# Reordering the attention stage of a two-layer decoder kernel, cutting two weight loads into pieces, and transposing the second layer's normed rows by DMA with their norm weight applied on Pool

## The chip, the cores and the metric

The kernel runs on the 8 cores of one Trainium2 chip, one core per prompt of the batch, with no communication between cores. The metric is device microseconds of the slowest core.

## What is computed

The reference is one inference step of two residual layers over 8 prompts of 2048 tokens and 128 single-token samples, model width 1024. Each core takes one prompt and 16 samples.

```
h  = rmsnorm(x) * g0
[q k v g a_low hb gate_b gate_c z_b] = h @ w_in_a
o  = gated linear attention (4 heads, chunks, running state S), rmsnorm per head, * silu(g)
y  = gate_b * dwconv3(gate_c * hb) * silu(z_b)
x1 = x + [o, y] @ w_out_a
h1 = rmsnorm(x1) * g1
u  = a * sigmoid(a_gate)          # a, a_gate, z = h1 @ w_in_c + b_in_c
y2 = silu(layernorm(dwconv31(u) + b_dw)) * silu(z)
out = rmsnorm(x1 + y2 @ w_out_c + b_out_c)
```

The weights of the two norms, `g0` and `g1`, act along the model width. The matmuls of both layers want the normed rows transposed, model width on the partitions, so that the weight is then one number per partition and block of 128 columns of the width.

## The kernel before, in words

It has three stages on each core. **P1** (to about 262 us) norms and transposes the rows and runs the short convolution branch. **P2** (262 to 668 us) is the attention, in 16 tiles of 128 tokens. **C** (668 us to the end) is the second layer: for `c` of 8 channel blocks, five projection pieces `b` (`pe_cproj`, L971), then the width-31 convolution of block `c - 1` as four pairs `y`, then the `z` projection, the layer norm and the output projection.

All engines have written-out instruction streams with semaphores. TensorE's order in a tile `t` of P2 is `pe_P2` (L898), ScalarE's `act_P2`, VectorE's `dve_P2`. TensorE begins a tile with the low-rank gate code of tile t + 1 (`pe_low`, L717), the scores of tile t (`pe_sc`, L773), the eight transposes of the normed second-layer rows of tile t - 2 (`pe_h1`, L856), and the gate logits of t + 1 (`pe_la`, L727), which need VectorE's `dve_low` of the code (L1522). Then, in the first eight tiles, one half of the samples' state work (`pe_state`, L880 and L891). Then `pe_o` (L787, L789), which needs `dve_sc` (L1540), `pe_ds` (L798), the projection `v0` of t + 1, `pe_b` (L733, which needs ScalarE's Ln, L1169), projections `q`, `g0`, the second half of the state work, `k`, `g1`, `v1`, all at L755, and the output projection of the tile (L823, L831).

ScalarE begins a tile with `act_x1(t - 1)`: the squares of the finished rows, which it writes into `xn1` as scratch (L1245), then Ln and Exp for the reciprocal root (L1247, L1249). Then `act_front1` (Exp and Ln of the gate, L1166 and L1169), `act_v` (L1183), `act_front2` (L1175 to L1178), `act_onorm` (L1202 to L1209), in the first eight tiles two casts of the samples' states (`act_cast`, L1236), `act_S` (L1194), and the gates' Silu (`act_g`, L1225).

VectorE makes the normed rows (`dve_xn1`, L1595) in the next tile, and after TensorE's transposes takes them out of PSUM times `g1` into `hT` (`dve_h1`, L1608). There is one `xn1` buffer. SyncE (SP) stores the finished rows to HBM (`sp_x1`, L420) and loads the next rows (`sp_x`, L412). Pool loads and stores the samples' states (L569, L598; each load waits until the store from its buffer has landed), adds the output bias to the rows of tiles 8 to 15 (`pool_xb`, L626), loads `Wab` (L618) and in C builds the convolution's weights, 64 groups `g` (L640), eight at a time as the convolution frees them. Behind group 31 it issues the eight loads `Wz` (L647), behind group 47 the one 2 MB load `Woc` (L651).

PSUM banks in P2 are handed out in rotation over five banks, in the order of the calls of `r5`: an accumulation may begin only when the one five places before it in that order has been read out. So `v1` of t + 1 needs the bank that `g0` had in the first eight tiles (between them stand two `pd`, `k` and `g1`), and `g0` needs that of `v0`.

In C, SP stores `u` of block `c` to HBM (L474), waits for it to land, reloads it regrouped as `X` (L479, eight DMAs), loads rows for the end (L491) and stores the convolution's result (L499), in that order.

## Time and profile before

| | |
|---|---|
| median of 3 runs | 979.86 us (979.64 to 981.11) |
| the profiled execution's own time | 981.23 us |
| its span, slowest core (core 0) | 980.1 us |
| spans of the 8 cores | 963.5 to 980.1 us |
| PE busy | 886.8 us (90%) |
| DVE, ACT, POOL busy | 534.1, 459.5, 231.7 us |
| HBM read and written | 109.42 MB, 40.57 MB |

PE is TensorE, DVE VectorE, ACT ScalarE, POOL GpSimd, SP SyncE. A busy share is an average over stages. The words in brackets behind a timeline row give the idle time just before it and the engine or transfer that ended it.

### The profile page before, as it was taken

The numbers are of one execution on the slowest core, as the hardware profiler recorded it, in microseconds if no ns is written. First come the engines' busy times: TensorE is split into PE (matmuls) and PEld (weight loads), VectorE is DVE, ScalarE is ACT, GpSimd is POOL, SyncE is SP. The second block draws the span as 40 slices with busy tenths as digits, with TensorE's granted clock in tenths as the row PEclk, the third lists the DMA queues.
The fourth block names the chain that finished last, engine by engine and source line by source line (L and its number), as shares of the span: only waits on it lengthen the run. The fifth ranks groups of instructions, "written<-read, shape, count | busy, mean of one in ns | idle before, by whom it ended". The sixth has DMA issues, their size and how long they took to land.

```text
span 980.1 us, 17802 instructions; the slowest of 8 cores (963.5 to 980.1 us)
## 1 busy us (share of the span) xinstructions
PE 886.8 (90%) x5635; PEld 479.4 (49%) x5695; DVE 534.1 (54%) x980; ACT 459.5 (47%) x941; POOL 231.7 (24%) x230
## 2 busy tenths in 40 slices
PE   1899999999789899999999999989999969998995
PEld 1555555555444444444444444445555636554542
DVE  3677656565536455555544444444344533447887
ACT  4554222222246456556555555542333413665673
POOL 2000100000111222222101111223545736725440
PEclk9999999999989999999999999999999989999998
DMA  8991399500044433333301111195365884554385
GB/s 232 237 178 27 41 174 169 91 1 1 26 107 137 140 130 130 130 129 130 108 22 44 43 45 44 44 181 153 110 214 141 204 203 159 154 136 141 88 309 218
DMA packets 64727, 121.73 MB, mean 124 GB/s; under 512 B 6767, under 2 KB 41087, under 8 KB 63453
## 3 DMA queue, kind: packets, MB, share of 16 engines
q1 hardware_dynamic: 51357, 75.76, 24.3%
q0 software_dynamic: 13280, 44.83, 22.6%
q8 instruction: 49, 0.80, 0.3%
q14 instruction: 41, 0.34, 0.1%
HBM read 109.42 MB, written 40.57 MB: 153 GB/s over the span
## 4 chain that ended last, share of the span: by engine, by line
PE 67%; ACT 11%; DMA 8%; issue 6%; DVE 5%; SPq 2%; POOL 1%; ACTq 0%; DVEq 0%; POOLq 0%; another core or an unknown queue 0%
PE ps L696 19%; PE ps L755 12%; PE ps L983 8%; PE ps L1030 5%; PE ps L823 5%; PE ps L831 5%; PE ps L1054 4%; DMA glas<-sb_s0r 2%; PE ps L998 2%; DMA sb_cc<-ud 2%; DMA sb_rr<-x 2%; DMA ud<-sb_cc 2%; ACT sb_rr L1134 1%; ACT L1247 1%; ACT sb_xn L1245 1%
## 5 line engine op out<-in xcount | busy, mean ns | idle before, releaser
L696 PE MATMUL ps<-sb_hT,sb_Wsc 128*128 128x416 bf16 (+1 forms) x1280 | 226.2, 340 | 1.2 <-DVE sb_hT L1454 1.2
L755 PE MATMUL ps<-sb_rr,sb_hT 128*128 128x512 bf16 x747 | 174.5, 385 | 1.3 <-issue 0.3
L696 PEld LDWEIGHTS ps<-sb_hT,sb_Wsc 128*128 128x128 bf16 x1280 | 125.7, 98 | 100.4 <-issue 4.1
L755 PEld LDWEIGHTS ps<-sb_rr,sb_hT 128*128 128x128 bf16 x768 | 75.1, 99 | 86.5 <-issue 7.4
L983 PE MATMUL ps<-sb_hT,sb_rr 128*128 128x416 bf16 (+1 forms) x640 | 113.0, 338 | 0.7 <-DVE sb_cc L1722 0.7
L640 POOL TENSOR_TENSOR sb_cc<-sb_cc 128x640 bf16<-128x640 f32 x64 | 79.3, 1275 | 67.7 <-PE ps L998 67.6
L983 PEld LDWEIGHTS ps<-sb_hT,sb_rr 128*128 128x128 bf16 x640 | 62.0, 98 | 49.4 <-issue 0.8
L569 POOL DMA_DIRECT2D sb_s0r<-sgla x32 | 22.6, 708 | 236.1 <-DVE sb_yT L1493 140.8
L1245 ACT ACTIVATE sb_xn<-sb_xt 128x1024 bf16<-128x1024 f32 x16 | 16.9, 1056 | 118.8 <-PE ps L856 100.7
L1722 DVE SCALAR_TENSOR_TENSOR sb_cc<-ps,sb_smalls,sb_cc 128x416 bf16<-128x416 f32 (+1 forms) x40 | 37.8, 948 | 51.6 <-ACT sb_cc L1367 51.5
L823 PE MATMUL ps<-sb_Wob,sb_yT 128*128 128x512 bf16 x252 | 61.9, 387 | 0.2
L1367 ACT ACTIVATE sb_cc<-ps,sb_smalls 128x416 f32<-128x416 f32 (+1 forms) x40 | 24.2, 604 | 78.5 <-PE ps L983 78.5
L831 PE MATMUL ps<-sb_rr,sb_omTf 128*128 128x512 bf16 x245 | 57.3, 380 | 0.6
L1586 DVE TENSOR_TENSOR sb_xt<-ps,sb_xt 128x512 f32<-128x512 f32 x32 | 22.1, 692 | 62.5 <-PE ps L831 62.5
L1030 PE MATMUL ps<-sb_hT,sb_rr 128*128 128x512 bf16 x249 | 55.5, 379 | 0.6 <-issue 0.3
L1148 ACT ACTIVATE sb_szb<-ps 128x416 f32<-128x416 f32 (+1 forms) x40 | 20.6, 514 | 74.5 <-PE ps L696 74.5
L1479 DVE SCALAR_TENSOR_TENSOR sb_tb<-sb_ub,sb_smalls,sb_tb 128x416 f32<-128x416 f32 (+1 forms) x40 | 25.8, 645 | 48.9 <-ACT sb_tb L1150 48.9
L998 PE MATMUL ps<-sb_cc 128*128 128x256 bf16 x320 | 42.3, 283 | 8.6 <-DMA sb_cc<-ud 8.6
L626 POOL TENSOR_TENSOR sb_xt<-sb_xt,sb_s0r 128x512 f32<-128x512 f32 x14 | 17.5, 1265 | 135.4 <-DVE sb_xn L1595 135.4
L1146 ACT COPY sb_rr<-ps 128x416 f32<-128x416 f32 (+1 forms) x40 | 20.0, 500 | 60.4 <-PE ps L696 57.4
L1054 PE MATMUL ps<-sb_rr,sb_cc 128*128 128x512 bf16 x187 | 43.0, 390 | 3.4 <-POOL sb_cc L669 2.7
L1556 DVE SCALAR_TENSOR_TENSOR sb_Ut<-sb_Ut,sb_dec,ps 128x256 f32<-128x256 f32 x60 | 26.0, 477 | 31.9 <-PE ps L798 31.7
(258 smaller groups left out, 1371.6 us busy)
## 6 DMA issues: line engine op xcount, KB each, us to landing
sb_rr<-x SPq DMA_DIRECT2D x16, 512.0 KB, 17.6
sb_xt<-x SPq DMA_DIRECT2D x16, 512.0 KB, 3.7
sb_s0r<-sgla POOLq DMA_DIRECT2D x32, 256.0 KB, 3.0
glas<-sb_s0r POOLq DMA_DIRECT2D x32, 256.0 KB, 3.0
x1d<-sb_xt SPq DMA_DIRECT2D x16, 512.0 KB, 2.6
yd<-sb_cc SPq DMA_DIRECT2D x64, 128.0 KB, 4.1
sb_cc<-yd SPq DMA_DIRECT2D x32, 256.0 KB, 4.2
sb_Wsc<-w_sc POOLq DMA_DIRECT2D x7, 1024.0 KB, 30.5
```

Source lines behind the costliest of these rows:

```text
L640: pool.tensor_tensor(out=Wcv[g % 8].rearrange("k m (p c) -> k (m p) c", p=8), in0=eye16.rearrange("k (o c) -> k o c", o=1).broadcast_to([1 ...
L696: mm = pe.matmul(bk(key)[:, :n], Wsc[c % 5][:, g, kc, :], hT[:, kc, 416 * b:416 * b + n], start=(kc == 0), stop=(kc == 7))
L755: mm = pe.matmul(bk((nm, t))[:nt(t), :], hT[:, kc, col0(t):col0(t) + nt(t)], WG[nm][:, kc, :], start=(kc == 0), stop=(kc == 7))
L823: pe.matmul(bk(key)[:], yT[:, c, col0(t):col0(t) + 128], Wob[:, c, n * 512:(n + 1) * 512], start=(c == 0), stop=False)
L831: mm = pe.matmul(bk(key)[:], omTf[:, kc * 128:(kc + 1) * 128], Wot[:, kc, n * 512:(n + 1) * 512], start=False, stop=(kc == 7))
L983: mm = pe.matmul(bk(key)[:, :n], Wab[c][:, kc, g, :], hT[:, kc, 416 * b:416 * b + n], start=(kc == 0), stop=(kc == 7))
L998: mm = pe.matmul(bk(key)[:, 256 * i:256 * (i + 1)], Wcv[g % 8][:, m, :], X[c % 2][:, g % 8, 4 - m:260 - m], start=(m == 0), stop=(m == 4))
L1030: mm = pe.matmul(bk(key)[:], Wz[:, c, kc, :], hT[:, kc, 1024 * h + 512 * j:1024 * h + 512 * (j + 1)], start=(kc == 0), stop=(kc == 7))
L1054: mm = pe.matmul(bk(key)[:], ycT[b][:, c, 128 * p:128 * (p + 1)], Woc[:, c, n * 512:(n + 1) * 512], start=(c == 0), stop=(c == 7))
L1245: act.activation(out=xn1[:], in_=xt[t % 2][:], func=AF.Square, accum_out=ssq1[:, t:t + 1]).then_inc(S("act_ssq1"), 1)
L1556: ins = dve.scalar_tensor_tensor(out=Ut[:, h, :], in0=Ut[:, h, :], scalar=dec[(t - 1) % 3][:, h:h + 1], in1=pd, op0=ALU.mult, op1=ALU.add)
L1722: dve.scalar_tensor_tensor(out=uc[c % 2][:, :, 52 * b:52 * b + np_ // 8], in0=pa[:, :np_].rearrange("k (n p) -> k p n", p=8), scalar=bias, ...
```

## The change

- TensorE no longer transposes the second layer's rows, except those of the samples, and VectorE no longer takes them out of PSUM. In their place SP issues one DMA transpose per tile from `xn1` into `hT`, and Pool multiplies that part of `hT` by `g1` in place. The bank rotation loses its 16 places `h1`. ScalarE's reuse of `xn1` and TensorE's projections in C wait on the new semaphores.
- In P2 `low` of tile t + 2 and `sc` of tile t + 1 move from the head of a tile to between the two halves of the last output projection of the tile before; VectorE's parts move with them.
- On ScalarE `front1` moves ahead of `x1`, and the two state casts ahead of `onorm`.
- In C the loads of `Wz` are issued one behind each of the groups 16 to 23, and `Woc` in eight pieces behind every fourth group from 27 to 55. Of the row loads `xo` the second to the seventh are spread otherwise over the blocks: 1 in block 4, then two in each of blocks 5, 6 and 7, where before it was two in each of 4, 5 and 6 and the last in 7.
- Near the end the samples' reciprocal root is computed on ScalarE two rows earlier.

```diff
@@ PSUM rotation, each tile
-        if nx:
-            r5(("a", t + 1))
-        r5(("sc", t))
-        if t >= 2:
-            r5(("h1", t - 2))
...
         r5(("out1", t))
+        if t < 14:
+            r5(("a", t + 2))
+        if nx:
+            r5(("sc", t + 1))
@@ SP
+    def sp_h1(t):
+        sp.wait_ge(S("dve_xn1"), t + 1)
+        sp.dma_start_transpose(out=hT[:, :, t * 128:(t + 1) * 128], in_=xn1[:]).then_inc(S("h1_in"), 16)
...
         for t in range(15):
+            sp_h1(t)
             sp_x1(t)
...
         sp.dma_start(out=phase, in_=D["c_phase"]).then_inc(S("phase_in"), 16)
+        sp_h1(15)
         sp.wait_ge(S("out_glap"), 16)
         sp.dma_start(out=bobc, in_=D["bobc"]).then_inc(S("bobc_in"), 16)
...
-                for q in range(max(0, 2 * c - 7), min(8, 2 * c - 5)):
+                for q in ((0,), (1,), (2, 3), (4, 5), (6, 7))[c - 3] if c >= 3 else ():
@@ Pool
             if j < 28:
                 pool_s0(j + 4)
+            if j % 4 == 3 and j > 3:
+                pool_h1(j // 4 - 1)
+        pool_h1(7)
...
         for t in range(8, 13):
             pool_xb(t)
+            pool_h1(t)
...
+    def pool_h1(t):
+        pool.wait_ge(S("h1_in"), 16 * (t + 1))
+        cols = hT[:, :, t * 128:(t + 1) * 128]
+        pool.tensor_tensor(out=cols, in0=cols, in1=sm["g1T"].rearrange("p (k o) -> p k o", o=1).broadcast_to([128, 8, 128]), op=ALU.mult).then_inc(S("pool_h1"), 1)
...
     def pool_C():
+        pool_h1(15)
         pool.wait_ge(S("bobc_in"), 16)
         pool_xb(15)
...
-            if g == 31:
+            if g == 15:
                 pool.wait_ge(*is_full(("g0", 15)))
                 pool.wait_ge(*is_full(("g1", 15)))
-                for c in range(8):
-                    pool.dma_start(out=Wz[:, c], in_=D["w_z"][c]).then_inc(S("wz_in"), 16)
-            if g == 47:
                 for n in range(2):
                     pool.wait_ge(*is_full(("out%d" % n, 15)))
-                pool.dma_start(out=Woc, in_=D["w_oc"]).then_inc(S("woc_in"), 16)
+            if 16 <= g < 24:
+                pool.dma_start(out=Wz[:, g - 16], in_=D["w_z"][g - 16]).then_inc(S("wz_in"), 16)
+            if 24 <= g < 56 and g % 4 == 3:
+                pool.dma_start(out=Woc[:, g // 4 - 6], in_=D["w_oc"][:, g // 4 - 6]).then_inc(S("woc_in"), 16)
@@ TensorE
         for t in range(16):
-            if nx:
-                pe_low(t + 1)
-            pe_sc(t)
-            if t >= 2:
-                pe_h1(t - 2)
             if nx:
                 pe_la(t + 1)
...
             pe_out_o(t, 0)
+            if t < 14:
+                pe_low(t + 2)
+            if nx:
+                pe_sc(t + 1)
             pe_out_o(t, 1)
...
             for t in XTILES[b]:
-                pe.wait_ge(*is_read(("h1", t)))
+                if t < 16:
+                    pe.wait_ge(S("pool_h1"), t + 1)
...
-                if c == 0 and b in (0, 2):
-                    pe_h1(14 + b // 2)
                 pe_cproj(c, b)
@@ ScalarE
         if t > 0:
-            act.wait_ge(*is_full(("h1", t - 1)))
+            act.wait_ge(S("h1_in"), 16 * t)
...
         for t in range(16):
+            if nx:
+                act_front1(t + 1)
             if t > 0:
                 act_x1(t - 1)
...
-                act_front1(t + 1)
                 act_v(t + 1, 0)
                 act_front2(t + 1)
+            if t < 8:
+                act_cast(4 * t + 2)
+                act_cast(4 * t + 3)
             act_onorm(t)
-            if t < 8:
-                act_cast(4 * t + 2)
-                act_cast(4 * t + 3)
             act_S(t, 0)
@@ VectorE
         for t in range(16):
-            if nx:
-                dve_low(t + 1)
-            dve_sc(t)
-            if t >= 2:
-                dve_h1(t - 2)
...
             dve_out(t, 0)
+            if t < 14:
+                dve_low(t + 2)
+            if nx:
+                dve_sc(t + 1)
             dve_out(t, 1)
```

## Rows read from the trace of the kernel before

**Rows 1.** Spans and granted clock of the cores.
```profile
core 0: 980.1 us, clock 0.977
core 2: 963.5 us, clock 0.986
```
**Rows 2.** TensorE's waits on core 0: total us, times, longest us.
```profile
PE ps L998 <- DMA sb_cc<-ud: 8.6, 1, 8.6
PE ps L891 <- ACT sb_snr L1236: 8.0, 8, 3.2
...
PE ps L812 <- DVE sb_om L1564: 3.5, 1, 3.5
```
**Rows 3.** Timeline of TensorE, head of tile 11: start us, us, instructions.
```profile
554.84 0.61 PE L856 MATMUL ps<-sb_identb,sb_xn 128*128 128x128 bf16 x8
555.75 0.38 PE L727 MATMUL ps<-sb_wgu,sb_aaug 128*128 128x512 bf16 x1 [0.31 <-DVE sb_aaug L1522]
556.67 0.27 PE L787 MATMUL ps<-sb_vbf,sb_scm 128*128 128x256 bf16 x1 [0.54 <-DVE sb_scm L1540]
...
557.76 1.89 PE L755 MATMUL ps<-sb_rr,sb_hT 128*128 128x512 bf16 x8
560.17 0.38 PE L733 MATMUL ps<-sb_la,sb_trib 128*128 128x512 bf16 x1 [0.52 <-ACT sb_la L1169]
```
**Rows 4.** Timelines of VectorE in tile 11 and TensorE in tile 5.
```profile
555.42 0.68 DVE L1540 TENSOR_TENSOR sb_scm<-ps,sb_trib 128x512 bf16<-128x512 f32 x1
...
412.30 0.61 PE L856 MATMUL ps<-sb_identb,sb_xn 128*128 128x128 bf16 x8
...
423.06 5.35 PE L755 MATMUL ps<-sb_rr,sb_hT 128*128 128x512 bf16 x23
```
**Rows 5.** Timeline of ScalarE in tile 5.
```profile
413.00 1.06 ACT L1245 ACTIVATE sb_xn<-sb_xt 128x1024 bf16<-128x1024 f32 x1 [7.18 <-PE ps L856]
...
416.02 0.58 ACT L1166 ACTIVATE ps<-ps 128x512 f32<-128x512 f32 x1
...
417.68 0.58 ACT L1183 CAST sb_vbf<-ps 128x512 bf16<-128x512 f32 x1 [0.30 <-PE ps L755]
...
421.45 1.14 ACT L1236 CAST sb_snr<-sb_s0r 128x512 bf16<-128x512 f32 x2
422.49 1.70 ACT L1194 ACTIVATE sb_Sbf<-sb_Ut,sb_dec 128x256 bf16<-128x256 f32 x4
...
425.50 0.60 ACT L1225 ACTIVATE sb_sghr<-ps 128x512 f32<-128x512 f32 x1
```
**Rows 6.** Timeline of ScalarE, a table load ahead of `front1`'s first Exp.
```profile
269.40 1.28 ACT L1166 ACT_TABLE_LOAD   x1 [6.70 <-PE ps L725]
```
**Rows 7.** Timeline of ScalarE in tile 1, the second state cast.
```profile
322.86 0.62 ACT L1236 CAST sb_snr<-sb_s0r 128x512 bf16<-128x512 f32 x1 [2.46 <-DMA sb_s0r<-sgla]
```
**Rows 8.** DMA issues: KB each, median us from issue to landing.
```profile
sb_s0r<-sgla POOLq DMA_DIRECT2D x32, 256.0 KB, 3.0
...
sb_cc<-yd SPq DMA_DIRECT2D x32, 256.0 KB, 4.2
```
**Rows 9.** Timelines of VectorE, TensorE and Pool at the start of C.
```profile
672.43 0.75 DVE L1595 TENSOR_SCALAR sb_xn<-sb_xt,sb_rstd 128x1024 bf16<-128x1024 f32 x1 [1.69 <-ACT sb_rstd L1249]
...
675.45 6.80 PE L983 MATMUL ps<-sb_hT,sb_rr 128*128 128x416 bf16 x38 [0.67 <-DVE sb_cc L1722]
...
677.96 2.49 POOL L626 TENSOR_TENSOR sb_xt<-sb_xt,sb_rr 128x512 f32<-128x512 f32 x2 [20.47 <-DMA sb_rr<-bobc]
```
**Rows 10.** Chain of work that ended last, in order of time, in C.
```profile
759.97 10.91 DMA ud<-sb_cc
...
789.31 16.38 DMA sb_cc<-ud
806.15 2.29 PE ps L998 x10
```
**Rows 11.** Timeline of Pool in C, the `Woc` load.
```profile
788.78 0.60 POOL L651 DMA_DIRECT2D sb_rr<-w_oc  x1
```

More of the change, by code:

```diff
@@ L325, in build_nc @@
         r5(("out1", t))
+        if t < 14:
+            r5(("a", t + 2))
+        if nx:
+            r5(("sc", t + 1))
     for st in range(9):
         for b in range(5):
-            if st == 0 and b == 0:
-                U.take(("h1", 14), 4)
-            if st == 0 and b == 2:
-                U.take(("h1", 15), 5)
             if st < 8:
@@ L845, in pe_out_s, with pe_h1 @@
         mm.then_inc(*fills(key))
-    def pe_h1(ti):
-        src = oms if ti == 16 else xn1
-        if ti == 16:
-            pe.wait_ge(S("dve_xns"), 1)
-        else:
-            pe.wait_ge(S("dve_xn1"), ti + 1)
-        pe.wait_ge(*is_free(("h1", ti)))
-        tv = bkb(("h1", ti))
-        for kc in range(2 if ti == 16 else 8):
-            mm = pe.transpose(tv[:, kc * 128:(kc + 1) * 128], src[:, kc * 128:(kc + 1) * 128], identb[:])
-        mm.then_inc(*fills(("h1", ti)))
+    def pe_h1():
+        pe.wait_ge(S("dve_xns"), 1)
+        pe.wait_ge(*is_free(("h1", 16)))
+        for kc in range(2):
+            mm = pe.transpose(bkb(("h1", 16))[:, kc * 128:(kc + 1) * 128], oms[:, kc * 128:(kc + 1) * 128], identb[:])
+        mm.then_inc(*fills(("h1", 16)))
     def pe_xq(i):
```

42 lines of the change are left out of this document (22 added, 20 removed).

## The prediction

> **What bounds the kernel now.** I read the cores first. The slowest core has 980.1 us and a core that is hardly disturbed 963.5 us, at clocks of 0.977 and 0.986 [rows 1], so some of the slowest core's time is its own. Then TensorE's waits, since TensorE is busy for 90% of the span: on the slowest core the largest single wait, 8.6 us, is for `X` in C; the waits of the state matmuls for the casts come to 8.0 us in eight tiles; and the last tile of P2 has 3.5 us for `om` [rows 2]. Then one tile of P2 in order of time. In tile 11 TensorE spends 5.33 us from the start of the `h1` transposes (554.84) to the start of `b` (560.17), with three gaps in it: for the gate code, for the masked scores, for ScalarE's Ln [rows 3]. So in P2 TensorE is bound by short round trips to VectorE and ScalarE, and in C the slowest core is bound by a transfer.
>
> **The change part by part: P2 from tile 8 on.** What has to be issued in those 5.33 us without the transposes: `la`, one matmul of 512 columns, 0.22; `o` and `ds0`, 1.09 (556.67 to 557.76); `v0`, eight matmuls at 0.216, 1.73 [rows 3]. That is 3.04 us, so 2.3 us are there to be had: 0.4 of transposes and 1.9 of gaps and of their fill. The edit moves `low` and `sc` ahead of the last half of the output projection, which issues for 1.73 us. VectorE has in that time `out0`, `low` and `sc`; `sc` takes 0.68 [rows 4], `out0` is as wide, `low` a quarter of it, so 1.6 us or so, the length of the cover, and with `sc` done the `la` matmul has nothing to wait for; I cost both at nothing. If the cover were gone, the two gaps of 0.31 and 0.54 would be back.
>
> The Ln is another matter. ScalarE now does `front1` first, but a table load stands in it: in the one place where the trace has `front1` directly behind a Silu, the load begins only when the matmul's result is there and takes 1.28 us [rows 6]. So Ln is done at 0.42 (the `la` matmul and its semaphore) + 1.28 + 1.36 (`front1`, 416.02 to 417.38, the end of the work before the 0.30 of idle time ahead of `v0`) = 3.06 us behind the start of `la` [rows 5, 6], and TensorE wants it at 3.04: some 0.1 left. Then ScalarE does `x1` without a table load, 3.02 - 1.28 = 1.74, and the copy of `v0`, 0.58, so it is through at 5.38; `g0`, which takes the bank of `v0`, is wanted at 3.04 + 2.27 = 5.3 (`b` and `bl` 0.32, `ds1` 0.22, `q` 1.73) [rows 5]. Again some 0.1 to 0.2. I take 2.0 us saved in each of the seven tiles 8 to 14: 14.0 us. The bounds are nothing saved beyond the transposes (0.4 a tile) and all 2.3.
>
> **Tiles 0 to 7.** Here ScalarE is late. The start of `h1` to the start of `v1` takes 412.30 to 426.5 (423.06 plus 16 matmuls), 14.2 us [rows 4]; less 2.3 TensorE would be at `v1` after 11.9. But `v1` takes the bank of `g0`, and that is read by a Silu at the end of ScalarE's chain: 0.42 + 1.28 + 1.36 + 1.74 (as above) + 3.77 (`v0`, `front2`, `onorm`: 417.68 to 421.45) + 1.04 (casts) + 3.01 (`S` and the Silu's table, 422.49 to 425.50) + 0.60 = 13.2 us, 13.3 with the semaphore [rows 5, 6]. So a new wait of 1.4 us of TensorE for ScalarE stands before `v1`, and the tile saves 14.2 - 13.3 = 0.9 us. The wait of the state matmuls, 8.0 us in total [rows 2], goes into that: it is gone, but `v1`'s wait is there in its place. In tile 1 the cast waits for a state load by 322.86 [rows 7], and `onorm` (2.3 us) is now queued behind it. `g0` is then read at 323.4 + 2.3 + 3.0 + 0.6 = 329.3, where TensorE would be at `v1` at 322.86 + 0.76 + 0.33 + 3.46 = 327.4: 1.8 us lost. Seven tiles by 0.9 less 1.8 is 4.5 us. Bounds: 0 and 8 times 2.3.
>
> **The last tile** has no `v`, `q` or `k`, and ScalarE's chain from `x1` to the Silu sets its length, as the wait of 3.5 us for `om` shows [rows 2]; none of that chain is shortened, so I cost it at nothing saved.
>
> **The transposes on SP, Pool's multiplications.** No row shows a DMA transpose. A transfer of 256 KB, as many bytes, lands after 3.0 or 4.2 us [rows 8]; the 64 KB pieces of `X` landed up to 16.4 us after their issue when the queues were full [rows 10]. I take 4 to 5 us, nearest the transfer of the same size on the same queue. Below nothing is excluded, since what it replaces is already counted. In tiles 0 to 14 who waits is ScalarE's next `x1`, which overwrites `xn1`, some 16 us later in the later tiles and 19 in the first eight; Pool's multiplication, which I put at 2.5 us for 1024 columns by the two of 512 at 677.96 [rows 9], is wanted only in C. On SP the store of the finished rows is queued behind the transpose and its wait: some 8 us later, and the next load of that buffer after it, still over a tile ahead of its use. On Pool the state loads stand behind it: it comes after the fourth load of a tile, where Pool has idle time. All of this I cost at nothing, covered by those 16 us.
>
> Tile 15 is the exception. `xn1` is done at 673.18; the transpose is queued on SP behind `wtap`, and ahead of `bobc`, which landed at 677.9 [rows 9]. So the transpose lands at about 678, Pool is through by 680.7, and TensorE, which goes on at 675.45 with 32 matmuls of pieces 2 and 3 at 0.176, wants it at 681.1: 0.3 us as price. `bobc` and Pool's next work are some 3 us later, against 4 to 5 us until the first convolution. The end of the first two pieces was bound by ScalarE's `x1`, not by `h1`, so nothing is saved there. At the upper bound, 16.4 us, the transpose lands at 689.7 and TensorE stands 11 us.
>
> What speaks against moving a transpose to the DMAs is the Trainium skill, page "VectorE: DVE Perf Modes", section "The three transpose paths": 390 ns on TensorE and 1309 ns on the DMA for a block of 128 by 128. Eight such blocks in a row would be an estimated 10.5 us by that page, and the sum would be 956 us instead of 951.
>
> **The loads in C.** On the slowest core `u` of block 4 took 10.9 us to land and `X` of block 5 16.4 us; the 2 MB `Woc` had been issued at 788.78, at the same moment as that `X` [rows 10, 11]. TensorE stood 8.6 us, and then its first two groups of ten matmuls took 2.3 us each, at the lower clock, where ten matmuls of the same 256 columns issue in 1.1 [rows 3, 10]. That is 2.1 to 2.4 us more. In pieces, 0.5 MB of `Woc` goes to a block instead of 2 MB at once, and `Wz` comes in block 2, which has no row loads. I take 10.7 us saved (8.6 + 2.1), less the 0.3 above. Bounds: nothing, and 10.9. The other row loads and the samples' root near the end sit beside work that is not waited for.
>
> **Sum.** 14.0 + 4.5 + 10.7 - 0.3 = 28.9 us. The profiled execution's own time of 981.23 us becomes 952.3; the median of the runs is 1.4 us below that execution, so 951.0.
>
> **The rivals.**
> *ScalarE does not hold up the first tiles* (0.08): if the table load runs in the idle time ahead of `front1`, the chain is 1.28 us shorter and the tiles save 2.1; 7 x 1.2 + 1.5 more, 941 us. For it: ScalarE is idle for over 7 us there [rows 5]. Against it: the load behind the wait [rows 6].
> *The transpose is moved block by block* (0.13): it lands halfway between 4.2 and 16.4, after 10.3 us, at 683.6; Pool is through at 686.1, and TensorE loses 5.0 us more before piece 4. 956 us. By that rule of the page above it would be this one.
> *The congestion moves on* (0.10): with two row loads and two pieces of `Woc` in each of blocks 5 and 6, `X` is late there as before, and the 10.7 us stay: 962 us. For it: the queues were full for two blocks, not only behind `Woc` [rows 10].
> *Slower* (0.07): the transposes land after more than the 16 to 19 us between `xn1` and the next `x1`. Then ScalarE, and behind it `v0`, `front2` and TensorE, wait in every tile. It decides from about 19 us: 2.5 x 7 in the later tiles and 14 at the start of C take back the 28.9. At 25 us it is 8.5 x 7 + 6 x 7 + 20, some 120 us against 29 saved: 1070 us. For it: if the pieces are as small as 32 bytes the number of packets is 8192. Against it: the plain transfers of this size at 3 to 4 us.
> *It does not do what it says* (0.02): each gap of TensorE comes back at a bank that ScalarE holds, and the congestion stays, 979 us.
>
> **How the numbers follow.** The forecast has 0.60, and 951 us with 946 to 957 as its own range. The range reaches from 943, where half of the first rival's gain is in, to 963, which takes in the second and third. Outside are the first rival and the last two, 0.17. Faster by over 0.2% (2 us, about what a measurement can tell here) is 0.60 + 0.13 + 0.10 + 0.08 = 0.91, within it 0.02, slower 0.07.
>
> **What would show it.** In the changed profile: `la` and the first `o` of a tile without idle time before them; in tiles 0 to 7 a wait of 1 to 2 us at L755 for ScalarE's Silu and none at the state matmuls; the ScalarE table load at the head of `front1`; tile 11 about 2 us shorter, tile 5 about 0.9; the last transpose landing near 5 us behind `xn1` and piece 4 of block 0 with no or a small wait for Pool; no wait for `X` above 1 to 2 us on any core. The prediction is wrong if ScalarE waits for a transpose, if a wait for `X` over 3 us is left, or if the first eight tiles shrink as much as the later ones.

## The result, and the profile after

After: 967.84 us as the median of three runs (962.95 to 970.04), before: 979.86. The ratio is 0.9865, with an interval of 0.9836 to 0.9895. (Executions in which one die ran at a much lower clock are left out of every time and ratio here, so that some kernels have few runs.) In a second timing on another chip it was 0.9879 [0.9850, 0.9908]. So the kernel is 1.2 to 1.4% faster: some 12 us, where I had forecast 28.9, and 968 us lie outside my range of 943 to 963. The profiled execution took 962.95 us, so the trace shows the fastest of the three.

Cores after, span and granted clock of TensorE, to be held against [rows 1]:

```profile
core 0: 959.2 us, clock 0.983
...
core 2: 961.0 us, clock 0.984
...
core 5: 961.8 us, clock 0.981
```

The slowest core gained 18 us, core 0 gained 21, but core 2, which was hardly disturbed before, gained 2.5. Whatever the change saved on every core in P2 must have been lost again somewhere on core 2.

**P2.** Timeline of TensorE on core 0, the heads of tiles 10 to 12 (tile 11 begins at 542.14), against [rows 3], and of ScalarE beside it (start us, us, instruction, idle time before it and what ended it):

```profile
520.98 0.38 PE L742 MATMUL ps<-sb_wgu,sb_aaug 128*128 128x512 bf16 x1
...
542.14 0.38 PE L742 MATMUL ps<-sb_wgu,sb_aaug 128*128 128x512 bf16 x1
542.36 0.27 PE L802 MATMUL ps<-sb_vbf,sb_scm 128*128 128x256 bf16 x1
...
543.45 1.89 PE L770 MATMUL ps<-sb_rr,sb_hT 128*128 128x512 bf16 x8
545.54 0.38 PE L748 MATMUL ps<-sb_la,sb_trib 128*128 128x512 bf16 x1 [0.20 <-issue]
...
565.03 0.38 PE L742 MATMUL ps<-sb_wgu,sb_aaug 128*128 128x512 bf16 x1
```
```profile
542.60 1.28 ACT L1178 ACT_TABLE_LOAD   x1 [7.97 <-PE ps L742]
543.90 0.58 ACT L1178 ACTIVATE ps<-ps 128x512 f32<-128x512 f32 x1
```

`la` and `o` have no idle time before them, 0.20 us is left before `b`, and the table load stands behind the result of `la`, as forecast. From `la` to `la` tile 10 takes 21.16 us (520.98 to 542.14) instead of 22.85, and tile 11 takes 22.89 (542.14 to 565.03) instead of 24.82: 1.7 and 1.9 us saved, 2.0 forecast. Tile 5 takes 23.56 (407.44 to 431.00) instead of 24.31 (413.54 to 437.85), 0.75 against 0.9. The first matmul of C's projection starts on core 0 at 649.57 instead of 668.55, so 19.0 us earlier, where my terms add up to 18.5; the median over the eight cores is 16.7 (665.0 to 648.3).

The sum hides two misses that cancel. TensorE on core 0, before and then after, at `la` of tiles 2 and 8 and at the wait for `om` in the last tile (`la` of tile 0 starts at 287.54 and 287.53):

```profile
340.26 0.38 PE L727 MATMUL ps<-sb_wgu,sb_aaug 128*128 128x512 bf16 x1 [0.64 <-DVE sb_aaug L1522]
486.11 0.38 PE L727 MATMUL ps<-sb_wgu,sb_aaug 128*128 128x512 bf16 x1 [0.31 <-DVE sb_aaug L1522]
...
660.79 0.61 PE L812 MATMUL ps<-sb_identb,sb_om 128*128 128x128 bf16 x8 [3.47 <-DVE sb_om L1564]
```
```profile
336.48 0.38 PE L742 MATMUL ps<-sb_wgu,sb_aaug 128*128 128x512 bf16 x1
478.11 0.38 PE L742 MATMUL ps<-sb_wgu,sb_aaug 128*128 128x512 bf16 x1
...
641.33 1.01 PE L827 MATMUL ps<-sb_identb,sb_om 128*128 128x128 bf16 x8 [5.42 <-DVE sb_om L1578]
```

Tiles 0 to 7 save 8.0 us together, where I had 4.5: tile 1, from 311.69 to 340.26 before and from 310.26 to 336.48 after, saves 2.35 us instead of losing 1.8, since the cast that had waited for a state load until 322.86 now waits only until 319.83. From tile 8 to the start of C it is 11.0 us, where I had 14.0: in the last tile the wait for `om` grows from 3.5 to 5.4 us, on every core.

Two waits sit in tile 5. Timeline of TensorE on core 0:

```profile
408.55 0.39 PE L890 MATMUL ps<-sb_vS,sb_kms 32*128 32x256 bf16 x4 [0.73 <-DVE sb_xt L1600]
420.92 1.89 PE L770 MATMUL ps<-sb_rr,sb_hT 128*128 128x512 bf16 x7 [0.52 <-ACT sb_sghr L1237]
```

The second is `v1` behind `g0`'s Silu, forecast at 1.4 us; the first, the state matmul behind VectorE's `out1`, I had not seen. Together they are 1.25.

**The start of C**, on core 5, the slowest. Timelines of Pool, SP, ScalarE, and TensorE:

```profile
628.11 3.24 POOL L625 DMA_DIRECT2D sb_rr<-w_ab  x6
...
633.99 1.70 SPq L412 DMA_TRANSPOSE sb_hT<-sb_xn  x1
...
653.43 1.06 ACT L1257 ACTIVATE sb_xn<-sb_xt 128x1024 bf16<-128x1024 f32 x1 [13.98 <-DMA sb_hT<-sb_xn]
...
659.66 5.59 PE L997 MATMUL ps<-sb_hT,sb_rr 128*128 128x416 bf16 x22 [4.87 <-DVE sb_cc L1733]
```

And all 16 transposes of that core (the durations are those of SP's issue):

```profile
L412 SPq DMA_TRANSPOSE sb_hT<-sb_xn x16: 1222/1265/2997, 318.7 to 657.5; - x16
...
  ACT sb_xn L1257: 14.0, 1
...
DMA to landing us min/median/max: 3.0/3.7/19.4
```

The median is 3.7 us (on core 0: 3.1), where I took 4 to 5. One takes 19.4: that of tile 14, issued at 633.99, 2.6 us behind the last of six pieces of `Wab` that Pool issued within 3.2 us (3 MB). ScalarE stands 14.0 us for it, since its last `x1` writes its squares into `xn1`, the source of that transpose. Then `xn1` of tile 15, `u` of the first piece and with it TensorE are late: 4.87 us of idle time where [rows 9] have 0.67. Not all of that is the late transpose: core 7, where it lands after 14.6 us, still has 1.55 us there.

**The blocks of C**, on the same core. Timelines of VectorE, Pool and TensorE in block 5:

```profile
752.91 0.97 DVE L1733 SCALAR_TENSOR_TENSOR sb_cc<-ps,sb_smalls,sb_cc 128x416 bf16<-128x416 f32 x1 [3.27 <-ACT sb_cc L1380]
753.79 4.65 DVE L1758 TENSOR_TENSOR sb_cc<-sb_cc 128x480 f32<-128x480 f32 x1
754.95 0.59 POOL L666 DMA_DIRECT2D sb_rr<-w_oc  x1
755.56 2.35 POOL L645 TENSOR_TENSOR sb_rr<-sb_rr 128x1024 f32<-128x1024 f32 x1
...
759.12 0.94 DVE L1733 SCALAR_TENSOR_TENSOR sb_cc<-ps,sb_smalls,sb_cc 128x416 bf16<-128x416 f32 x1
759.98 0.66 DVE L1758 TENSOR_TENSOR sb_cc<-sb_cc 128x480 f32<-128x480 f32 x1
760.21 5.68 PE L997 MATMUL ps<-sb_hT,sb_rr 128*128 128x416 bf16 x32 [2.61 <-DVE sb_cc L1733]
...
782.83 7.11 PE L997 MATMUL ps<-sb_hT,sb_rr 128*128 128x416 bf16 x32 [2.58 <-DVE sb_cc L1733]
```

This is the loss that every core has. L1758 is VectorE's product of the samples' taps, 0.66 us at 759.98 and 4.65 at 753.79. The long one ends at 758.44, half a microsecond behind Pool's addition to a row (757.91). Until then the next `u` (L1733) cannot start, and TensorE, which needs its bank, stands 2.6 us. The same comes 22.6 us later, and there 32 matmuls take 7.11 us instead of 5.68. No core waits for `X` any more. In the kernel before, core 2 in the same block:

```profile
761.50 1.11 DVE L1747 TENSOR_TENSOR sb_cc<-sb_cc 128x480 f32<-128x480 f32 x1
762.05 2.77 POOL L631 TENSOR_TENSOR sb_rr<-sb_rr 128x1024 f32<-128x1024 f32 x1
```

There VectorE got in after 0.5 us, and it was Pool's addition that took longer (2.77 us against 2.35). The product with its 0.65 us was in the trace before the change, and so was Pool's work beside it; I never costed the one against the other.

On core 0, for which I have both kernels: P2 gave 19.0; in C 10.9 us went (8.6 for `X`, 2.3 of slow matmuls behind it), and in their place came 2.60 + 2.59 for VectorE, 1.65 of slow matmuls behind the second, and 2.2 at the start (2.85 us of idle time instead of 0.67). That leaves 1.9 of my 10.4. The slow matmuls go with a lower granted clock: 0.50 of full speed, the level of 1.2 GHz, from 806 to 811 us before, behind the 8.6 us in which TensorE stood, and a mean of 0.77 from 780 to 787 us after, behind the second wait for VectorE.

### The profile page after: what moved, and what is told of

It reads as the page before. It is cut to its first block, busy times and chain, and to the rows that moved or that the text cites. A ratio compares the mean times of both kernels' runs of the same rounds, so it can differ in the third digit from the quotient of the medians.

```text
span 961.8 us, 17613 instructions; the slowest of 8 cores (953.8 to 961.8 us)
## 1 busy us (share of the span) xinstructions
PE 880.7 (92%) x5567; PEld 469.3 (49%) x5567; DVE 527.5 (55%) x964; ACT 457.7 (48%) x941; POOL 267.7 (28%) x253
## 4 chain that ended last, share of the span: by engine, by line
PE 71%; ACT 10%; DVE 7%; DMA 6%; issue 5%; POOL 1%; DVEq 0%; ACTq 0%; SPq 0%; POOLq 0%
PE ps L711 19%; PE ps L770 12%; PE ps L997 10%; PE ps L1044 6%; PE ps L846 5%; PE ps L838 5%; PE ps L1068 4%; PE ps L1012 3%; DMA glas<-sb_s0r 2%; DMA sb_hT<-sb_xn 2%; DMA sb_rr<-x 2%; ACT sb_rr L1146 1%; ACT sb_Sbf L1206 1%; DVE sb_cc L1758 1%; ACT L1237 1%
## 5 line engine op out<-in xcount | busy, mean ns | idle before, releaser
L997 PE MATMUL ps<-sb_hT,sb_rr 128*128 128x416 bf16 (+1 forms) x640 | 116.4, 344 | 10.1 <-DVE sb_cc L1733 10.1
L770 PEld LDWEIGHTS ps<-sb_rr,sb_hT 128*128 128x128 bf16 x768 | 73.6, 98 | 92.4 <-issue 13.8
L997 PEld LDWEIGHTS ps<-sb_hT,sb_rr 128*128 128x128 bf16 x640 | 62.8, 99 | 61.9 <-issue 14.6
L1733 DVE SCALAR_TENSOR_TENSOR sb_cc<-ps,sb_smalls,sb_cc 128x416 bf16<-128x416 f32 (+1 forms) x40 | 37.8, 947 | 54.2 <-ACT sb_cc L1380 54.2
L1380 ACT ACTIVATE sb_cc<-ps,sb_smalls 128x416 f32<-128x416 f32 (+1 forms) x40 | 24.1, 605 | 87.1 <-PE ps L997 87.1
L846 PE MATMUL ps<-sb_rr,sb_omTf 128*128 128x512 bf16 x256 | 60.6, 380 | 0.0
L633 POOL TENSOR_TENSOR sb_hT<-sb_hT,sb_smalls 128x1024 bf16<-128x1024 bf16 x16 | 30.4, 1901 | 54.8 <-DMA sb_hT<-sb_xn 54.7
L684 POOL TENSOR_TENSOR sb_cc<-sb_cc 128x512 bf16<-128x512 f32 x24 | 33.0, 1379 | 45.0 <-ACT sb_cc L1347 43.9
L1578 DVE SCALAR_TENSOR_TENSOR sb_om<-ps,sb_rso,sb_sghr 128x256 bf16<-128x256 f32 x64 | 26.8, 478 | 29.1 <-ACT sb_sghr L1237 29.1
```

The source lines that it names most:

```text
L633: pool.tensor_tensor(out=cols, in0=cols, in1=sm["g1T"].rearrange("p (k o) -> p k o", o=1).broadcast_to([128, 8, 128]), op=ALU.mult).then_i ...
L684: pool.tensor_tensor(out=ycT[b][:, c, :], in0=sl[k % 2], in1=szc[u % 10][:, 512 * (b % 2):512 * (b % 2 + 1)], op=ALU.mult).then_inc(S("poo ...
L770: mm = pe.matmul(bk((nm, t))[:nt(t), :], hT[:, kc, col0(t):col0(t) + nt(t)], WG[nm][:, kc, :], start=(kc == 0), stop=(kc == 7))
L846: mm = pe.matmul(bk(key)[:], omTf[:, kc * 128:(kc + 1) * 128], Wot[:, kc, n * 512:(n + 1) * 512], start=False, stop=(kc == 7))
L997: mm = pe.matmul(bk(key)[:, :n], Wab[c][:, kc, g, :], hT[:, kc, 416 * b:416 * b + n], start=(kc == 0), stop=(kc == 7))
L1733: dve.scalar_tensor_tensor(out=uc[c % 2][:, :, 52 * b:52 * b + np_ // 8], in0=pa[:, :np_].rearrange("k (n p) -> k p n", p=8), scalar=bias, ...
```

## The experiments

The theory after the trace: (A) VectorE's product is kept out while Pool works without a gap, and Pool's run in a block has become longer; (C) the transpose of tile 14 is late because of the `Wab` pieces ahead of it. Rivals: (B) `u` is late because of the DMA queues or ScalarE; (D) a DMA transpose is slow beside any other traffic; and, for the kernels with one part alone, (E) the held product comes with the new order of P2 and not with the loads. For P2, F is that the gain comes from the gaps that the order closes, G that the order works only with the transposes gone.

### The product moved: taps_late

```diff
-                if 3 <= c < 7 and b < 2:
-                    dve_taps_s(2 * c - 6 + b)
+                if 3 <= c < 7 and 2 <= b < 4:
+                    dve_taps_s(2 * c - 8 + b)
```

> Changed kernel, with VectorE's two products of the samples' taps in each of blocks 3 to 6 put behind the third and fourth piece of the block instead of the first and second. Theory A (VectorE's product, 0.65 us when alone, is held while Pool's weightings and the row's addition run, and takes 4.66 us in blocks 5 and 6, so the first u of the block is late and TensorE waits): all eight products take 0.65 to 1.3 us, the two waits of 2.6 us of TensorE for VectorE are gone, and with the slower matmuls behind them (7.33 us instead of 5.68 for 32) the time falls by 5 to 8.5 us, to a ratio of about 0.978 to 0.981 to the kernel before. Theory B (u is late because of what the DMA queues or ScalarE do in these blocks): the waits stay, ratio 0.986 as for the changed kernel.

959.71 us as the median, ratio 0.9809 [0.9777, 0.9841]. All eight products take 0.65 to 0.66 us. On core 5, block 6 (VectorE):

```profile
771.59 0.65 DVE L1758 TENSOR_TENSOR sb_cc<-sb_cc 128x480 f32<-128x480 f32 x1
774.10 0.66 DVE L1758 TENSOR_TENSOR sb_cc<-sb_cc 128x480 f32<-128x480 f32 x1
```

Both waits of 2.6 us are gone on all eight cores; that of the start of C stays (7.7 us on core 0). A holds, and is worth 0.56 to 0.70 points against the two timings of the changed kernel, 5.5 to 7 us; the interval touches that of the first timing (0.9841 and 0.9836) and lies clear of the second. The same instructions run on the same data; only the moment is another.

The shape of the conflict agrees with the Trainium skill, page "SBUF — State Buffer", section "SBUF: two separate sides": a VectorE operation with two SBUF inputs and a GpSimd operation that reads SBUF exclude each other by a lock, for the whole instruction. L1733 and L1742, which read PSUM and SBUF, kept their 0.95 and 0.69 us all along. But the product here was kept out for more than one instruction of Pool.

### What keeps VectorE out: woc_early

```diff
-            if 24 <= g < 56 and g % 4 == 3:
+            if 24 <= g < 56 and g % 4 == 1:
```

> Changed kernel, with each piece of Woc issued two weightings earlier on Pool, so that no DMA issue stands between the last weighting of a block and the addition to the row. Under theory A it tells what holds VectorE: if it is let in only where Pool has a gap or a DMA issue, the product of 4.66 us is still 3.5 to 4.6 us or longer; if the DMA issue just ahead of the addition is what keeps it out, the product takes 1.1 to 1.7 us as in the kernel before, where the addition to the row in block 5 follows the weightings directly, and TensorE's waits of 2.6 us are gone.

One run: 968.16 us. On core 1 TensorE's waits for VectorE in C are now four, 7.5 us in all; the product takes 4.60 to 4.64 us in blocks 5 and 6 on the cores read, and 2.3 to 2.4 in block 4 (1.73 before this edit). So the DMA issue just ahead of the addition is not what keeps it out. Why it was let in after 0.5 us in the kernel before, with the same addition behind the same weightings, is open; that the length of Pool's run decides is argued, not shown.

### The last pieces of Wab later: wab_late

```diff
             if c == 4:
                 pool.wait_ge(*is_full(("v0", 15)))
                 pool.wait_ge(*is_full(("v1", 15)))
+                pool_xb(14)
+                pool_h1(14)
             pool.dma_start(out=Wab[c], in_=D["w_ab"][c]).then_inc(S("wab_in%d" % c), 16)
-        pool_xb(14)
-        pool_h1(14)
```

> Changed kernel, with the last four of the eight pieces of Wab issued by Pool behind the multiplication of tile 14 instead of ahead of it. Theory C (the transpose of tile 14 takes 17.7 us to land since six pieces of Wab, 3 MB, were issued within 3.3 us just ahead of it, and ScalarE's last x1, which overwrites its source, waits 12.3 us for it): it lands in 6 to 10 us, ScalarE's wait shrinks to 4 us or less, TensorE's idle time at the start of C (2.9 to 5.2 us by core, and the lower clock behind it) is gone, and the time falls by 4 to 6 us, ratio 0.980 to 0.983. Rival D (a DMA transpose alone is slow when it meets any other traffic, here the stores of the last rows and of the state): it still lands after 15 us or more, and nothing changes, ratio 0.986.

Two runs, 967.88 and 975.09 us, too few for an interval, and no gain. ScalarE and TensorE, on core 5 and core 3:

```profile
650.49 1.06 ACT L1257 ACTIVATE sb_xn<-sb_xt 128x1024 bf16<-128x1024 f32 x1 [10.75 <-DVE sb_xt L1600]
```
```profile
655.55 5.79 PE L997 MATMUL ps<-sb_hT,sb_rr 128*128 128x416 bf16 x32 [1.55 <-DVE sb_cc L1733]
...
668.26 18.35 PE L997 MATMUL ps<-sb_hT,sb_rr 128*128 128x400 bf16 x96 [6.92 <-POOL sb_hT L633]
```

The mechanism of C holds: ScalarE now waits for VectorE's residual and no longer for a transpose, and TensorE has 1.55 us ahead of the third piece instead of 4.87. But the four pieces meet the next transpose, that of tile 15, whose issue took SP 4.84 us on core 0 instead of 1.24; TensorE waits up to 6.9 us for Pool's multiplication of it (3.3 us or more on four of the eight cores). The loss has moved by one transpose.

### Both: taps_wab

> Both edits together, the products of the taps behind the third and fourth piece and the last four pieces of Wab behind the multiplication of tile 14. If theories A and C hold, the gains add up, since they lie in different stretches: 9 to 14 us less than the changed kernel, ratio 0.972 to 0.977, some 950 to 955 us, and no wait of TensorE over 2.7 us in C. If neither holds: 0.986.

961.62 us, 0.9829 [0.9791, 0.9867], not better than the moved product alone. TensorE waits 1.1 to 4.5 us for Pool's last multiplication on seven of the eight cores. I was wrong that the gains add up: the second edit only traded.

### Wab in block 1: wab_block1

The product moved, and the last four pieces issued behind every second weighting of block 1:

```diff
+            if 8 <= g < 16 and g % 2 == 0:
+                pool.dma_start(out=Wab[g // 2], in_=D["w_ab"][g // 2]).then_inc(S("wab_in%d" % (g // 2)), 16)
```

> Changed kernel with the products of the taps behind the third and fourth piece, and the last four pieces of Wab issued in block 1 of C, one after every second weighting, instead of ahead of the multiplication of tile 14. In the run that had them behind that multiplication the transpose of tile 14 no longer held up ScalarE, but the last transpose came late and TensorE waited 3.3 to 4.5 us for Pool's last multiplication. If these pieces were what made both late: no wait of TensorE over 1 us for Pool's multiplication or for VectorE at the start of C on any core, and 952 to 957 us, ratio 0.970 to 0.976. If what is left of the traffic (the first four pieces, the state's store, the taps' weights) is enough to make a transpose late: a wait of 3 us or more stays, ratio 0.978 to 0.983.

967.81 us, 0.9875 [0.9857, 0.9892]: all of the moved product's gain is lost again. The start of C is clean (1.55 us), but the pieces meet `X`. TensorE's waits on core 0, and the wait itself:

```profile
PE ps L1014 <- DMA sb_cc<-ud: 10.2, 2, 6.7
```
```profile
705.62 2.29 PE L1014 MATMUL ps<-sb_cc 128*128 128x256 bf16 x10 [6.70 <-DMA sb_cc<-ud]
```

Neither of the two outcomes that I had written down: the start was mended, and the price came 50 us later. SP's eight stores of `y`, which take 4.6 us to issue at that place in the changed kernel, took 14.8 us there.

### Each part of the change alone

`loads_alone` is the kernel before with the changed loads in C (row loads, `Wz`, `Woc`); `order_alone` the kernel before with the attention's new order, the transposes of `xn1` kept on TensorE at the head of a tile; `transp_alone` the kernel before with the transposes and Pool's multiplication alone.

> Kernel before with the loads in C of the changed kernel alone (Wz, Woc in pieces, row loads spread). Theory A: the wait for X on the slowest core (8.6 us and 2.1 us of slow clock) goes, but the DMA issues between Pool's weightings stretch Pool's run in each block by 0.6 us a piece, so VectorE's product in blocks 5 and 6 is held for up to 4.7 us and TensorE waits 2.6 us twice on every core; the slowest core gains 2 to 6 us (ratio 0.994 to 0.998) and a core that was not disturbed gets 5 to 8 us longer. Rival E (the held product comes only with the changed order of P2, by another phase of the engines): no product over 1.8 us, no such waits, gain 8 to 11 us, ratio 0.989 to 0.992.

> Kernel before with the attention's new order alone: low and sc ahead of the last half of the output projection, front1 ahead of x1, the casts ahead of the head norm; the transposes of the normed rows stay on TensorE, at the head of a tile ahead of la, and so does VectorE's weighting. Theory F (the 19 us of P2 come from the gaps that the order closes, 1.9 us a tile, and only 0.4 us a tile from the transposes): the first matmul of C's projection comes 10 to 14 us earlier than before and the time falls by as much, ratio 0.986 to 0.990. Rival G (the order works only with the transposes gone, since VectorE's weighting of 1024 columns then stands in the round trip at the head of the tile): 0 to 5 us, ratio 0.995 to 1.0.

> Kernel before with the transposes on the DMA and the weighting on Pool alone; order and loads of before. Theory F: TensorE loses only 0.4 us of transposes a tile, and the gaps for VectorE and ScalarE grow where the transposes filled them: P2 2 to 6 us shorter, and 3 to 6 us are lost at the start of C by the late transpose of tile 14; ratio 0.996 to 1.004. Rival G: P2 is 10 us or more shorter, ratio below 0.993.

| kernel | ratio to before | first matmul of C, median over cores |
|---|---|---|
| loads_alone | 1.0037 [1.0018, 1.0055] | 664.1 |
| transp_alone | 1.0091 [1.0068, 1.0113] | 664.7 |
| order_alone | 0.9883 [0.9852, 0.9913] | 656.7 |
| the whole change | 0.9865 [0.9836, 0.9895] | 648.3 |
| before | 1 | 665.0 |

Two of three parts make the kernel slower by themselves, and the whole change is not told apart from the order alone. TensorE's waits in `loads_alone`, core 3:

```profile
PE ps L983 <- DVE sb_cc L1722: 5.8, 3, 2.6
...
PE ps L998 <- DMA sb_cc<-ud: 4.2, 1, 4.2
```

The waits of 2.6 us are there without the new order, on all eight cores, so the loads bring them (against rival E); and `X` is still late on four cores, by 2.5 to 5.3 us. So these loads alone do not take the wait for `X` away. The kernel is slower than before, not 2 to 6 us faster: my 10.7 us were wrong in sign for this part alone.

In `transp_alone` TensorE's wait for the gate code, 0.63 us ahead of `la` in a first tile before, is 1.08: it has grown by the 0.45 that the transposes filled. Timeline of TensorE on core 0, and its waits on core 6:

```profile
406.80 0.38 PE L741 MATMUL ps<-sb_wgu,sb_aaug 128*128 128x512 bf16 x1 [1.08 <-DVE sb_aaug L1531]
...
431.19 0.38 PE L741 MATMUL ps<-sb_wgu,sb_aaug 128*128 128x512 bf16 x1 [1.08 <-DVE sb_aaug L1531]
```
```profile
PE ps L1008 <- DMA sb_cc<-ud: 10.2, 2, 8.4
PE ps L993 <- DVE sb_cc L1725: 8.7, 1, 8.7
```

The tile takes 24.39 us instead of 24.31. The transposes win nothing while TensorE waits at that place, and cost up to 8.7 us at the start of C.

In `order_alone` the tile from `la` at 410.70 to `la` at 434.57 takes 23.87 us, 0.44 less than before; tile 10 takes 21.99, 0.86 less. P2 gains 8.3 us by the median, not the 10 to 14 expected. With the transposes as well it is 16.7. So the two parts of P2 need each other: moving the transposes alone gives 0.3 us, and on top of the order another 8.4. That this is because the order removes the wait into which the transposes had fitted is argued from the 0.45 us above.

### The old loads in the changed kernel, and a bar: after_old_loads, after_again

> The changed kernel itself, as the bar for the three others on the same chip: ratio 0.984 to 0.989 by its first timing (0.9865).

> Changed kernel with the loads in C of the kernel before (Wz in one go at the end of block 3, Woc as one load at the end of block 5, rows as before); the attention's order and the transposes as changed. If the new loads cost here what they cost alone (1.0037 against the kernel before, by VectorE's held product on every core against X on some): 2 to 5 us faster than the changed kernel, no wait of TensorE for VectorE of 2.6 us in blocks 5 and 6, and a wait of 5 us or more for X on some cores instead. If they gain what I forecast (10.7 us): 8 to 11 us slower than it.

0.9879 [0.9850, 0.9908] for the changed kernel itself, 0.9894 [0.9872, 0.9916] with the old loads: not told apart. But the traces differ much. With the old loads the fastest core takes 945.1 us, and three of the eight wait over 6 us for `X`; core 5:

```profile
PE ps L1012 <- DMA sb_cc<-ud: 9.1, 1, 9.1
```

With the new loads no core has that, every core has the two waits of 2.6 us, and the fastest core takes 953.9. The loads gave the slowest core what they took from all. I had expected a gain of 2 to 5 us or a loss of 8 to 11; neither came.

### The loads and the product in the kernel before: loads_taps

> Kernel before with the loads in C of the changed kernel and the products of the taps behind the third and fourth piece; order and transposes as before. Theory A: the held product (4.6 us) was what made the loads alone slower (1.0037); without it TensorE's two waits of 2.6 us are gone and the time is 5 to 8 us less than with the loads alone, ratio 0.995 to 0.999. If moreover X is not late on any core, as I had forecast for these loads: ratio 0.988 to 0.991. If it is late on some core as with the loads alone (4 to 5 us): 0.995 or more.

One run, 978.53 us, beside 980.97 and 981.16 of the kernel before: 0.997. No wait of 2.6 us for VectorE on any core, but `X` is late, by 3.0 to 6.8 us on the six cores read (all but 2 and 3). The two effects of the loads are separate; with one run the size stays open.

### The casts: casts_back

ScalarE's two casts behind the head norm again.

> Changed kernel with ScalarE's two casts of a tile behind the head norm again, as before. By my working of tiles 0 to 7, ScalarE's chain up to g0's Silu is the same length in either order, so the wait of v1 and that of the state matmuls are one wait in two places: the state matmuls wait about 1 us a tile again, v1's wait (0.5 us a tile) is gone or smaller, tile 1 no longer loses 1.9, and the first matmul of C's projection moves by less than 3 us either way. If the order of the casts is a gain by itself, it comes 5 us or more later.

Only cores 0 to 5 are read. The wait of the state matmuls is back, on core 1:

```profile
PE ps L901 <- ACT sb_snr L1248: 7.0, 8, 1.1
```

`v1`'s wait is no longer among the largest, and the first matmul of C comes at 647.5 to 651.4. It is one wait in two places, as expected; the order of the casts is worth under 1 us by the medians.

### Loads where nothing waits: tuned, tuned_pe, tuned2, tuned2_pe, tuned3

All of them have the product moved and issue Pool's loads of C at the ends of the blocks, where Pool is idle, and not between weightings. `tuned2` in short (a is a piece of `Wab`, z of `Wz`, o of `Woc`; one tuple per block):

```diff
-            if 16 <= g < 24:
-                pool.dma_start(out=Wz[:, g - 16], in_=D["w_z"][g - 16]).then_inc(S("wz_in"), 16)
-            if 24 <= g < 56 and g % 4 == 3:
-                pool.dma_start(out=Woc[:, g // 4 - 6], in_=D["w_oc"][:, g // 4 - 6]).then_inc(S("woc_in"), 16)
+            for kind, i in LATE[g // 8] if g % 8 == 7 else ():
...
+    LATE = ((), (("a", 4),), (("a", 5), ("z", 0)), (("a", 6), ("z", 1), ("z", 2)), (("a", 7), ("z", 3), ("z", 4)),
+            (("z", 5), ("z", 6), ("z", 7), ("o", 0)), (), tuple(("o", i) for i in range(1, 8)))
```

> Changed kernel with the products of the taps behind the third and fourth piece, and every load that Pool issues in C moved into the 9 us in which Pool is idle at the end of a block: the last four pieces of Wab one a block in blocks 0 to 3, Wz in blocks 2 to 4, Woc in blocks 5 to 7. If the time that is lost in C goes to transfers that meet X, the transposes or the taps' weights, and to VectorE's held product, then all of it goes: no wait of TensorE for X over 1 us on any core, none of 2.6 us for VectorE, at the start of C at most 1.6 us, and 948 to 955 us, ratio 0.967 to 0.974. If the queues are simply too full in C wherever the loads stand: a wait of 3 us or more for X stays on the slowest core, ratio 0.978 to 0.985.

> The same loads and taps, with the attention's new order, but the transposes on TensorE and the weighting on VectorE as in the kernel before. If the transposes on the DMA bring their 0.4 us of TensorE a tile and little else: 5 to 8 us more than the kernel above, ratio 0.974 to 0.981. If they bring nothing: the same as the kernel above. If they cost more at the start of C than they bring: less than it.

`tuned` has one run, 962.18 us, and `tuned_pe` two, 962.16 and 963.85 us, 0.9816 [0.9774, 0.9858]. In the trace of `tuned` the waits of 2.6 us for VectorE are gone, but `X` is late by 2.6 to 4.7 us on four cores at the first convolutions (683 us), where a piece of `Wab` issued at 674.5 met it, and by 2.7 and 4.8 us on two cores behind the three pieces of `Woc` at 798. `tuned2` has no load in these two blocks.

> Changed kernel, products of the taps behind the third and fourth piece, Pool's loads in C at the ends of blocks only, and now none in block 0 (where a piece of Wab at 674.5 met X, and TensorE waited 2.6 to 4.8 us at the first convolutions) and none in block 6 (where 768 KB of Woc at 798 met the last X, 2.7 to 4.8 us): the last four pieces of Wab in blocks 1 to 4, Wz in blocks 2 to 5, all but one piece of Woc behind block 7. If single loads that meet X are the whole of what is left: no wait for X over 1.5 us, 948 to 954 us, ratio 0.967 to 0.973. If X is late wherever its own traffic (stores of y, ud) is: a wait of 2 us or more stays on the slowest core, and 955 to 962 us, ratio 0.974 to 0.982.

> The same as the kernel above but with the transposes on TensorE and the weighting on VectorE. In the traces the first matmul of C's projection came 16.7 us earlier with order and transposes together, 8.3 us with the order alone and 0.3 us with the transposes alone (medians over the cores), so the transposes are worth 8 us once the order is changed, less what the last of them costs at the start of C. If that is nothing in this kernel: 6 to 9 us more than the kernel above, ratio 0.975 to 0.980. If it is the 3 us that were seen: 3 to 5 us more.

0.9788 [0.9761, 0.9816] for `tuned2` and 0.9861 [0.9837, 0.9885] for `tuned2_pe`, beside 0.9879 for the changed kernel on the same chip. `tuned2` (958.79, 959.34 and 961.88 us) beats both kernels: 2.1% faster than before, 0.9% faster than the change. It is not told apart from `taps_late` (0.9809 [0.9777, 0.9841]), so no run shows that moving the loads as well is worth time. No core waits for `X`, and none over 1.6 us at the start of C. The transposes are worth 0.73 points, 7 us, in it: most of the 8.4 of P2 are kept. What I had expected, 948 to 954 us, it missed; what is left is elsewhere. TensorE's waits on cores 4 and 5 of `tuned2`, 958.3 and 947.5 us long:

```profile
PE ps L1073 <- POOL sb_cc L689: 8.9, 1, 8.9
```
```profile
PE ps L1073 <- POOL sb_cc L689: 2.5, 1, 2.5
```

Pool waits there for a small store that SP issues behind the stores of `y`. This wait is 8.2 to 10.1 us on four cores, and 2.5 to 2.7 on all eight in `tuned`. `tuned3` moves most of `Woc` from in front of them: four pieces at the end of block 5, two behind the fourth weighting of block 7, two behind its last. It also issues the pieces of `Wz` earlier, from block 1 on, so that three pieces instead of two go at the end of block 2.

> The best kernel so far (0.9788, loads at the ends of blocks, none in blocks 0 and 6), with Woc no longer as seven pieces at once behind the last weighting: four pieces at the end of block 5, two behind the fourth weighting of block 7 and two behind the last. In the kernel above TensorE waited 8.9 us for Pool's first gate of the second part on a slow core and 2.5 us on a fast one, and Pool waited there for a small store that SP issued 7 us later behind the last stores of y. If the 1.8 MB of Woc in front of those stores were the cause: that wait is 2.5 to 3.5 us on every core, no wait for X over 1.5 us comes back, and 950 to 955 us, ratio 0.969 to 0.975. If the stores are late by themselves: 8 us stay on some cores, ratio 0.976 to 0.982. If the four pieces in block 5 meet the last X but one: a wait for X of 3 us or more, ratio 0.978 or more.

0.9841 [0.9827, 0.9856], worse than `tuned2`. The wait for Pool is 2.5 to 2.8 us on all eight cores, as the first theory had it, but `X` is late by 3.2 to 6.1 us in block 2 on seven of them. There, on core 3, the three pieces were issued from 711.32 on and `X` at 711.09; no run separates them from the rest of the edit. And an addition of VectorE is kept out as never before. VectorE and Pool on core 1:

```profile
805.06 18.29 DVE L1773 TENSOR_TENSOR sb_cc<-sb_cc 128x128 f32<-128x128 f32 x1 [0.17 <-DVE sb_cc L1770]
...
805.59 4.97 POOL L655 TENSOR_TENSOR sb_cc<-sb_cc 128x640 bf16<-128x640 f32 x4
810.50 1.14 POOL L673 DMA_DIRECT2D sb_rr<-w_oc  x2
811.63 11.56 POOL L642 TENSOR_TENSOR sb_rr<-sb_rr 128x1024 f32<-128x1024 f32 x5
```

L1773, an addition of two SBUF inputs of 128 columns, starts while Pool issues loads and ends at 823.35, with Pool's last addition (823.19). In `tuned2` it takes 1.11 us. TensorE then waits 6.5 us for the operations that follow it, on all eight cores. This is theory A once more, at 18 us instead of 4.

## Why the prediction was wrong, point by point

Of the 28.9 us forecast the profiled execution gave 18.3 (981.23 to 962.95 us) and the median 12.0. The step that failed most is the loads in C, the fourth point.

- **P2 from tile 8 on** (14.0 us) and **tiles 0 to 7** (4.5): 19.0 us on the core whose rows I used, against 18.5, but right in sum by luck. The later tiles and the last one gave 11.0: a tile saved 1.7 to 1.9 us instead of 2.0, and the last tile, which I had put at nothing, has 1.9 us more of waiting for `om`. The early ones gave 8.0: a tile saved 0.75 instead of 0.9, but tile 1, which I had losing 1.8 by a state load that came no earlier, saved 2.35. `v1`'s wait was there, at 0.5 us instead of 1.4; the state matmul's wait for VectorE (0.73), where the turn of the banks had changed, I had missed. My split, 0.4 of transposes and 1.9 of gaps, was wrong: the order alone gives half of P2's gain by the medians.
- **The transposes on SP** (4 to 5 us, costed at nothing): near, 3.1 to 3.8 us by the cores' medians, and no tile up to 13 made anyone wait on TensorE's path. The rival of the transpose block by block, drawn from the Trainium skill's 1309 ns a block (page "VectorE: DVE Perf Modes", section "The three transpose paths"), an estimated 10.5 us, did not come: eight blocks land in 3.1 us by the trace.
- **Tile 15, and "the end of the first two pieces was bound by ScalarE's `x1`, not by `h1`"** (0.3 us): wrong. I had looked at the last transpose, which landed in time, and not at the one before it, whose source ScalarE overwrites. My condition stood in the text: over 16 us ScalarE waits. It was met once, by tile 14, behind 3 MB of `Wab` that already lay in the trace of before. I took the landing time as one number for all 16 tiles; it goes with what is issued just ahead. The price at that place was 2.2 us on core 0, 4.2 on core 5 (0.9 of it also on cores whose transpose was in time), up to 5.5 on core 0 in the second timing, in which four of eight cores had 4.0 to 6.2 us of idle time there, with 24.1 to 24.7 us instead of 22.45 for the 128 matmuls behind it.
- **The loads in C** (10.7 us): this is the step that failed most. The wait for `X` did go, on every core, but not by the loads alone: with them in the kernel before it stays on four cores (`loads_alone`), and that kernel is 0.4% slower than before, not 1% faster. In its place came a wait on every core that I had not listed among the rivals: VectorE's product, queued between two `u`, is kept out until Pool stops. 2.6 us twice, and on core 0 1.65 us of slow matmuls behind it, so that of 10.9 us gained there 4.1 were left. That it is Pool's run, longer by its DMA issues, that keeps it out is argued; that the product's place beside Pool costs this is shown by `taps_late`. I wrote that in C the slowest core is bound by a transfer, and read Pool only as a queue of loads, not as an engine that VectorE's operations wait for.
- **The median 1.4 us below the profiled execution**: it is 4.9 us above it. The stalls at the start of C differ by core and run, and the metric takes the worst of eight cores; that this is the reason is likely, but the two slower runs have no trace.
- **Rivals**: congestion that moves on (0.10, 962 us) was nearest to what was measured in the profiled run, but `X` was not late; the number was near by luck, from another cause. Half of the first rival's 9.9 us would have put the lower end of the range at 946, not 943; the result lies past the other end.

## What to carry to other kernels

Ask of each operation that is moved not only which buffer and queue it waits for, but which operation of the other engine it will lie beside: VectorE with two SBUF inputs beside a long run of Pool is not an operation of 0.65 us. Smaller pieces of a load between computations lengthen the run of the engine that issues them, and each piece can meet a transfer that is waited for: in `wab_late`, `wab_block1` and `tuned` a moved piece made another transfer late. Issuing them where that engine is idle and no such transfer is due took the waits away in `tuned2`, but brought another one near the end. Where a metric takes the slowest of eight cores, a wait that comes on some cores costs almost as much as one on all, and a mend is only one if no core pays for it.

## What the runs showed of the hardware

A DMA transpose of 128 by 1024 bf16 from SBUF to SBUF takes SP 1.24 us to issue as a rule (8.5 in `wab_late` on core 3) and lands after 3.0 us at least, 3.1 as the median on core 0, and after 13.8 to 21.2 with 3 MB of loads issued just ahead (eight cores each of `after`, `after_again` and `taps_late`). Pool's multiplication of 1024 bf16 columns takes 1.90 us, where I had put 2.5. A VectorE product with two SBUF inputs, 0.65 us alone, took 4.6 us beside Pool's run in the kernels with the new loads that had it behind the first piece of a block (the changed kernel, `loads_alone`, `woc_early`), and an addition of 1.1 us or less took 18.3; it was kept out over several Pool instructions and over DMA issues between them. In the kernel before, one that started 0.6 us before the end of Pool's weightings was let in there, ahead of the addition; what decides between the two was not found.
